# Turning the second norm's sixteen blocks by transposing DMAs, with products at the start and w_pool's turn moved

**Trace summary.** The page is one execution under the profiler, slowest core; times in us unless marked ns, Lnnn a source line. Parts: engine busy times, 40 slices in busy tenths (PEclk is TensorE's granted clock), DMA queues, the critical chain, the costliest instruction groups (busy, mean ns, idle before and its releaser), DMA issues.

```text
span 699.6 us, 11587 instructions; the slowest of 8 cores (696.1 to 699.6 us)
## 1 busy us (share of the span) xinstructions
PE 675.2 (97%) x3704; PEld 322.3 (46%) x3704; DVE 446.3 (64%) x595; ACT 323.7 (46%) x631; POOL 190.1 (27%) x286
## 2 busy tenths in 40 slices
PE   2999899999999999999999999999999999999996
PEld 1454445444455445444444444444444444444442
DVE  4496857866656988888886132247777777733233
ACT  4364646454377666656655120125545545422112
POOL 3278302305101453543433000003434242320000
PEclk9999999999999999999999999999999999999999
DMA  8998636042986988864346033225444533002421
GB/s 189 199 212 226 186 135 214 0 162 90 172 271 183 154 148 140 151 107 89 60 68 121 6 135 121 101 110 106 76 78 73 86 65 61 1 3 88 145 99 61
DMA packets 23064, 82.08 MB, mean 117 GB/s; under 512 B 2955, under 2 KB 3467, under 8 KB 22749
## 3 DMA queue, kind: packets, MB, share of 16 engines
q0 software_dynamic: 9504, 35.26, 30.2%
q1 hardware_dynamic: 13357, 45.81, 19.4%
q10 hardware_dynamic: 144, 0.26, 0.1%
HBM read 98.19 MB, written 18.40 MB: 167 GB/s over the span
## 4 chain that ended last, share of the span: by engine, by line
PE 89%; DMA 9%; ACT 1%; POOL 0%; issue 0%; SPq 0%; DVE 0%; DVEq 0%; ACTq 0%; POOLq 0%
PE PS L322 53%; PE PS L404 30%; DMA slots<-w_str 5%; DMA regX<-xp 4%; PE PS L453 2%; PE PS L335 2%; PE PS L486 1%; POOL slots L1103 0%; PE PS L380 0%; SPq L1286 0%; ACT hbuf L556 0%; ACT hbuf L769 0%; ACT slots L780 0%; DVE slots L1048 0%; DVE regY L859 0%
## 5 line engine op out<-in xcount | busy, mean ns | idle before, releaser
L322 PE MATMUL PS<-h2T,slots 128*128 128x512 bf16 x1408 | 307.9, 379 | 0.0
L322 PEld LDWEIGHTS PS<-h2T,slots 128*128 128x128 bf16 x1408 | 136.2, 98 | 160.5
L715 ACT ACTIVATE regZ<-PS,cst_sb 128x1024 f32<-128x1024 f32 x88 | 106.0, 1204 | 124.0 <-PE PS L322 123.7
L993 DVE SCALAR_TENSOR_TENSOR regZ<-PS,cst_sb,regZ 128x1024 f32<-128x1024 f32 x88 | 112.9, 1283 | 51.0 <-ACT regZ L726 19.4
L404 PE MATMUL PS<-regY,regX 128*128 128x512 bf16 x660 | 144.6, 379 | 0.0
L1240 POOL TENSOR_TENSOR regX<-regZ 128x1024 bf16<-128x1024 f32 x44 | 87.7, 1993 | 190.2 <-ACT regZ L731 190.2
L322 PE MATMUL PS<-regY,slots 128*128 128x512 bf16 x512 | 116.8, 384 | 1.5 <-DVE regY L838 1.5
L998 DVE SCALAR_TENSOR_TENSOR regZ<-PS,cst_sb,regZ 128x1024 f32<-128x1024 f32 x88 | 113.0, 1284 | 6.7 <-DVE regZ L993 0.4
L404 PEld LDWEIGHTS PS<-regY,regX 128*128 128x128 bf16 x660 | 64.6, 98 | 79.5
L322 PEld LDWEIGHTS PS<-regY,slots 128*128 128x128 bf16 x512 | 49.5, 99 | 58.0 <-issue 4.5
L556 ACT ACTIVATE hbuf<-slots 128x1024 bf16<-128x1024 f32 x15 | 15.9, 1057 | 118.6 <-DVE slots L1032 118.6
(11 more groups left out here) (121 smaller groups left out, 486.3 us busy)
## 6 DMA issues: line engine op xcount, KB each, us to landing
slots<-w_str POOLq DMA_DIRECT2D x52, 512.0 KB, 6.4
regX<-xp SPq DMA_DIRECT2D x32, 512.0 KB, 5.0
x1d<-regX SPq DMA_DIRECT2D x16, 512.0 KB, 2.9
slots<-x1d SPq DMA_DIRECT2D x16, 512.0 KB, 3.3
yp<-slots SPq DMA_DIRECT2D x15, 512.0 KB, 2.8
regY<-w_down POOLq DMA_DIRECT2D x11, 512.0 KB, 7.1
regX<-w_out POOLq DMA_DIRECT2D x2, 1024.0 KB, 20.5
stf_sb<-st_ffn SPq DMA_DIRECT2D x1, 704.0 KB, 6.0
```

Of the source, the lines that this page charges most:

```text
L322: ins = e.matmul(out, lhsT=w[:, k, half * 128:(half + 1) * 128], rhs=rhsT[:, k, cols], start=k == 0, stop=k == 7)
L715: e.activation(out=t[:, h, 2:1026], in_=unit(where("up", H, j, h)), func=AF.Identity, scale=cc(C_FW + 3 * c), bias=cc(C_FB + c)).then_inc( ...
L993: e.scalar_tensor_tensor(out=t[:, h, 1:1025], in0=unit(u), scalar=cc(C_FW + 3 * c + 1), in1=t[:, h, 1:1025], op0=ALU.mult, op1=ALU.add).th ...
```

**Starting point.**

| what | value |
|---|---|
| median of 3 runs | 700.8 us (700.53 to 700.94) |
| profiled execution, its time / span of its slowest core | 701.29 us / 699.6 us |
| spans of the eight cores | 696.1 to 699.6 us |
| busy: TensorE / VectorE / ScalarE / GpSimd | 675.2 / 446.3 / 323.7 / 190.1 us |
| granted TensorE clock, mean of the core | 0.996 |
| DMA, mean | 117 GB/s, 82.08 MB in all |

**Computes.**

```python
def _layer(x, ...):
    h = _rmsnorm(x, norm_mix)
    proj = h @ w_in                                      # -> u | gb | gc | v, 512 wide each
    d = trailing means of u over 2/4/8/16 tokens, minus u
    a = einsum(d, w_pool) * pool_scale
    b = gb * causal_dwconv3(gc * v)
    x = x + concat([a, b]) @ w_out
    h = _rmsnorm(x, norm_ffn)                            # the second norm
    up = causal_dwconv3(h @ w_up) + bias                 # 2 x 2816 wide
    val, gate = up[..., :D_FF], up[..., D_FF:]
    x = x + (silu(gate) * val) @ w_down
y = _rmsnorm(x, norm_final)                              # D_MODEL = 1024, SEQ = 2048, 8 prompts
```

**Change tried.** The sixteen turns of the `h` blocks leave TensorE. SyncE issues one transposing DMA a block from `HB` into `h2T`, with three new semaphores `l_turn`, and VectorE multiplies by the weight in place in `h2T`. VectorE's multiplications stand at other places in its order than before, and a buffer of `HB` comes free when its DMA has landed. Two smaller edits go with it: TensorE runs 40 products of the identity with itself before the first transposes and 10 after each of the four, into a bank that nobody reads; and `w_pool` is turned and scaled one pair of columns earlier in in_proj(1).

```diff
--- before.py
+++ after.py
@@ -227,6 +227,7 @@
         l_slot = [sig(f"l_slot{i}", 16) for i in range(8)]
         l_xn = [sig(f"l_xn{i}", 16) for i in range(3)]
         l_xr = [sig(f"l_xr{i}", 16) for i in range(4)]
+        l_turn = [sig(f"l_turn{i}", 16) for i in range(3)]
         l_xd = [sig(f"l_xd{i}", 16) for i in range(NXD)]
         spilled = [sig(f"spilled{i}", 16) for i in range(4)]
         stored = [sig(f"stored{i}", 16) for i in range(NXD)]
@@ -317,6 +318,11 @@
                 emptied[u] = event
                 free.append(u)
 
+            def warm(n):
+
+                for _ in range(n):
+                    e.matmul(bank(4)[:, 0:128], lhsT=ident[:, :], rhs=ident[:, :], start=True, stop=True)
+
             def feat(w, half, rhsT, cols, out):
                 for k in range(8):
                     ins = e.matmul(out, lhsT=w[:, k, half * 128:(half + 1) * 128], rhs=rhsT[:, k, cols],
@@ -328,7 +334,7 @@
                 n = rows_of(name)
                 hb = normed(name)
                 placed[("turn", name)] = b
-                e.wait_ge(*(h_scaled if name[0] == "h" and name != "hs" else scaled)(name))
+                e.wait_ge(*scaled(name))
                 if ("turn", b) in emptied:
                     e.wait_ge(*emptied["turn", b])
                 for k in range(8):
@@ -388,12 +394,10 @@
                     if t == 0:
                         in_small(p)
                     if t == 1:
-                        if p == 2:
+                        if p == 1:
                             turn_pool()
                         elif 3 <= p <= 6:
                             fold(p - 3)
-                    if t >= 2 and p < 2:
-                        turn(f"h{t - 2}_{p + 2}", 6 + p)
                     if t < 3 and p in XTURN[t]:
                         i = XTURN[t][p]
                         turn(ahead(t, i), 6 if t == 0 else 6 + i % 2)
@@ -436,10 +440,6 @@
                     out_block(t, i)
                     if t == 0 and i == 1:
                         out_small()
-                    if i >= 2:
-                        turn(f"h{t}_{i - 2}", 6 + i % 2)
-                    elif t == 3:
-                        turn(f"h2_{i + 2}", 6 + i % 2)
                 if t == 0:
                     turn("hs", 6)
 
@@ -473,8 +473,6 @@
                         give(u, f_tap2(H, j, half))
                         if H == 0 and (half == 0 or j == 0) and j + 1 < NFF:
                             up_small(j + (j + half > 0))
-                    if H == 0 and j < 2:
-                        turn(f"h3_{j + 2}", 6)
 
             def down_part(H, i, u, ks):
                 return token_block(lambda k: actT[:, k, i * 128:(i + 1) * 128], 128, w_down_sb, ks, 0, NFF - 1, u)
@@ -516,8 +514,10 @@
                         give(u, added_s("d"))
 
             e.wait_ge(*made_ident())
+            warm(40)
             for i in range(4):
                 turn(f"x0_{i}", 6 + i % 2)
+                warm(10)
             in_proj(0)
             in_proj(1)
             out_proj(0)
@@ -540,7 +540,8 @@
                     e.wait_ge(*turned_ps("x0s"))
                 elif name[0] in "xh" and name not in ("x0s", "x0_3") and seq(name) >= 3:
                     m = seq(name) - 3
-                    e.wait_ge(*turned_ps(f"{name[0]}{m // 4}_{m % 4}"))
+                    before = f"{name[0]}{m // 4}_{m % 4}"
+                    e.wait_ge(*(turned_ps if name[0] == "x" else l_turn[m % 3])(before))
                 elif name[0] == "y" and name != "ys":
                     m = seq(name) - 2
                     if m >= 0:
@@ -652,6 +653,8 @@
 
             def in_proj(t):
                 for p, pair in enumerate(PAIRS):
+                    if t == 1 and p == 2:
+                        wp_scaled()
                     if t < 3 and p in XSTAT[t]:
                         stats_x(ahead(t, XSTAT[t][p]))
                     if pair[0][0] == "u":
@@ -659,9 +662,7 @@
                     elif pair[0][0] == "gc":
                         post_gcv(t, p)
                     if t == 1:
-                        if p == 2:
-                            wp_scaled()
-                        elif 3 <= p <= 6:
+                        if 3 <= p <= 6:
                             fold(p - 3)
 
             def out_proj(t):
@@ -707,7 +708,8 @@
                     if q >= NTP:
                         e.wait_ge(*act_new((q - NTP) // NFF, (q - NTP) % NFF))
                     elif q == 2:
-                        e.wait_ge(*turned_ps("h3_3"))
+                        e.wait_ge(*l_turn[0]("h3_3"))
+                        e.wait_ge(*l_turn[1]("h3_1"))
                     else:
                         e.wait_ge(*out_sm())
                         e.wait_ge(*stored_states(1))
@@ -831,9 +833,12 @@
                         if t >= 2 and i == 0:
                             e.wait_ge(*in_mm(t - 2, "gb", 3))
                     else:
-                        if name == "h0_0":
-                            e.wait_ge(*d_new_s(0))
                         to = h2T[:, :, seq(name) * 128:(seq(name) + 1) * 128]
+                if name[0] == "h" and name != "hs":
+                    e.wait_ge(*l_turn[seq(name) % 3](name))
+                    e.tensor_tensor(out=to, in0=to, in1=cst_sb[:, g:g + 8].unsqueeze(2).to_broadcast([128, 8, n]),
+                                    op=ALU.mult).then_inc(*turned.now(name))
+                    return
                 e.wait_ge(*turned_ps(name))
                 e.tensor_tensor(out=to, in0=tr(where("turn", name))[:, :, 0:n],
                                 in1=cst_sb[:, g:g + 8].unsqueeze(2).to_broadcast([128, 8, n]),
@@ -932,8 +937,8 @@
                         cv(t, p)
                     elif p == 7:
                         gate(t, p)
-                    if t >= 2 and p < 2:
-                        turn(f"h{t - 2}_{p + 2}")
+                    if t >= 2 and p in (0, 1, 3):
+                        turn(f"h{t - 2}_{(1, 2, 0, 3)[p]}")
                     if t < 3 and p in XTURN[t]:
                         turn(ahead(t, XTURN[t][p]))
                     if p == 5:
@@ -966,10 +971,10 @@
             def out_proj(t):
                 for i in range(4):
                     add_out(t, i)
-                    if i >= 2:
-                        turn(f"h{t}_{i - 2}")
-                    elif t == 3:
-                        turn(f"h2_{i + 2}")
+                    if t < 3 and i == 3:
+                        turn(f"h{t}_0")
+                    elif t == 3 and i < 3:
+                        turn(f"h2_{i + 1}")
                     invert(f"h{t}_{i}")
                     if t == 0 and i == 1:
                         add_small("o")
@@ -1002,8 +1007,8 @@
                 for j in range(NFF):
                     if H == 0 and j == 0:
                         small_taps(0)
-                    if H == 0 and j in (1, 2):
-                        turn(f"h3_{j + 1}")
+                    if H == 0 and 1 <= j <= 4:
+                        turn(f"h3_{j - 1}")
                     up_taps(H, j, 0)
                     if H == 0 and 0 < j < NFF - 1:
                         small_taps(j + 1)
@@ -1299,6 +1304,15 @@
                 n = 4 * t + i
                 e.dma_start(out=x1d[n * 128:(n + 1) * 128, :], in_=xr[i]).then_inc(*spilled[i].now(t))
 
+            def turn(t, i):
+
+                n = 4 * t + i
+                name = f"h{t}_{i}"
+                if n == 0:
+                    e.wait_ge(*d_new_s(0))
+                e.wait_ge(*h_scaled(name))
+                e.dma_start_transpose(out=h2T[:, :, n * 128:(n + 1) * 128], in_=HB[n % 3]).then_inc(*l_turn[n % 3].now(name))
+
             def load_xd(m):
                 if m < NXD:
                     e.wait_ge(*in_mm(3, *PAIRS[m][1]))
@@ -1345,8 +1359,11 @@
             for t in range(4):
                 for i in range(4):
                     spill(t, i)
+                    if i > 0:
+                        turn(t, i - 1)
                     if t < 3 and i > 0:
                         load_xr(t + 1, i - 1)
+                turn(t, 3)
                 if t < 3:
                     load_xr(t + 1, 3)
                 if t == 0:
```

**Forecast.** TensorE, busy 97% of the span, was taken to bound the kernel: 700.8 less 7.0 for the turns, less 3.0 for w_pool, plus 0.5 for VectorE, about 691 us, range 686.5 to 698.

**Outcome.** The edit hardly moved the run time (+0.24%).

The changed kernel takes 702.4 us (701.8 to 703.8) against 700.9 us of the kernel before in the same sessions: 1.0024 times as long, with a 95% interval of 1.0015 to 1.0033. It is slower by a quarter of a per cent, where 691 us was forecast. The profiled execution's slowest core spans 700.5 us, its fastest 694.8 us; before, the cores lay between 696.1 and 699.6 us. Core by core, four are shorter than before, three longer and one the same, and the slowest sets the time.

A forecast was written before the change was run, and what follows sets the result against it.

The forecast's parts named there:

- 0.44 us of TensorE each, 16 times, 7.0 us: Between a block's transposes and the next block's products: sixteen turns leave TensorE, each freeing 0.44 us, 7.0 us off the time.
- so mostly it should be there: Turned blocks: a 512 KB spill lands in 2.9 us, VectorE asks about 7.8 us after issue, so 256 KB mostly landed.
- The time on the other side: about 715 us: out_proj(2) and out_proj(3): transposing DMAs of 7 us or more, queued on SyncE, slow eight blocks 3 us each; slower, chance 0.11.
- VectorE's 0.5 us at up_proj: Start of up_proj: VectorE has two more multiplications where it has little slack, adding 0.5 us.
- up to 4 us, of which I count 3: First fold: turning w_pool a pair earlier removes the 2.38 us wait for ScalarE and most of 1.7 us slow products.
- I count nothing: Products at the start lift the clock, freeing 1.4 us, counted as none: TensorE waits longer for x at 66.43 us.

**Why the prediction was wrong.**

The main cause: the turns left TensorE as forecast, but ScalarE cannot norm a block before the DMA has read the block three before out of the same buffer, and those DMAs landed 6.2 us after their issue in the middle and up to 8.6 us on the slowest core (medians of 5.1 to 6.2 us by core), in place of the 3 us or so that had been assumed. On the four slowest cores ScalarE ended the last norm of out_proj(3) no earlier than before the change (0 to 2.2 us later), so TensorE, which came to up_proj 3 us earlier on the median core and 5 us on the slowest, waited 0.3 to 3.6 us for it, and on the three slowest cores its clock then fell to the lower of its two levels for part of the next products (sixteen took 4.84 to 5.83 us in place of 3.62, and the granted clock from 216 to 226.5 us was 0.67 to 0.84); core 7 waited 3.26 us and kept its clock.

With six buffers instead of three, and nothing else changed but the waits that go with them, the kernel took 698.6 us against 702.4 us (0.9971 and 1.0024 of the kernel before), and no core's clock fell there any more (granted 1.00 from 205 to 232 us). A second loss, of 3.0 us on the slowest core, lay in in_proj(2), where TensorE waited for VectorE. On the slowest core the two losses, 9.3 us against a kernel that had only lost the turns, are more than the 7.0 us won, and so the time rose.

- **"0.44 us of TensorE each, 16 times, 7.0 us".** Right as a mechanism and in size: out_proj(2) and out_proj(3), with six turns, went from 30.30 to 27.63 us on the median core, 0.44 us a turn. It was wrong to take it for time. Of the 7.0 us, 5.3 us showed up in four stretches. In in_proj(2) and at the start of up_proj the stretches were 3.4 and 3.2 us longer on the median core than with the turns merely gone, together 6.6 us; on the slowest core 3.0 and 6.3 us.
- **"so mostly it should be there": the step that failed.** This said that a turned block lands before it is wanted. A block of 256 KB was priced from a spill of 512 KB that landed in 2.9 us, and held against VectorE, which was to ask 7.8 us after the issue. Both halves were off. The landing took 6.2 us, and issuing one turn held SyncE's queue for 2.1 to 2.2 us where a spill took 0.32 us, so that VectorE asked for the blocks of out_proj(2) 4.5 to 6.6 us after their issue on the slowest core; the spills slowed from 2.9 to 5.9 us. And the taker with the least slack was not VectorE but ScalarE, through the reuse of three buffers: the diff changes that very wait, and it was not followed. Moving VectorE's multiplications out of out_proj(2) and out_proj(3) changed nothing (702.3 us).
- **"The time on the other side: about 715 us".** This was the way to be slower: DMAs of 7 us or more, one after another, slow the eight blocks of out_proj(2) and out_proj(3). It named the right place, SyncE's queue among spills and loads, where the DMAs landed after 6.1 us in the middle and 8.6 us at most, but had the blocks themselves slowed. They were not: TensorE ran them at full pace, and the delay came out once, behind them, as ScalarE's lateness. Its chance of 0.11 was too low for a cost that no row showed.
- **VectorE's 0.5 us at up_proj.** Put at the wrong place: TensorE does wait 0.44 to 0.66 us for VectorE there on five cores, but before VectorE's first multiplication of up_proj. VectorE's cost was in in_proj(2): its multiplication of a fourth block stood ahead of a scaling that TensorE needs, and took 2.04 us instead of 1.22. With that one multiplication moved, the waits there fell from 2.5 to 0.9 us on the median core, and the stretch from 33.0 to 30.7 us.
- **Two stalls in a row.** Mending in_proj(2) alone, by that moved multiplication, gave next to nothing (702.0 us; 1.0009 of the kernel before against 1.0024, with intervals that overlap): TensorE was 1.9 us earlier and waited longer at up_proj, 3.6 us on the median core in place of 2.3. With six buffers as well, the time was 697.2 us, 0.9953 of the kernel before (0.9939 to 0.9968). So two edits against the stalls turn the same transposing DMAs into a gain, of 3 us and not of 7.
- **"up to 4 us, of which I count 3" for w_pool.** Wrong, and with the turns' wait the other term that failed: with only the products at the start and the earlier turn of `w_pool` the kernel took 700.6 us, 0.9994 of the kernel before (0.9983 to 1.0005). The wait of 2.38 us was that of core 0 in one execution; the other seven cores had 0 to 1.35 us there. In the changed kernel, with `w_pool` turned earlier, TensorE waits 0.7 to 1.6 us for VectorE at the second fold on seven of the eight cores, and out_proj(0) begins at 89.1 us against 89.35 us.
- **"I count nothing" for the products at the start.** Right: eight products went from 3.29 to 1.89 us (core 0 before, core 5 after), and no time came of it; on these cores TensorE waits 1.8 us for the scaling of a block of x at 42.7 us, where it waited 0.5 us before.

Not settled: 0.4 us in the long rest of the kernel (458.7 to 459.1 us), which every variant with transposing DMAs has, and of which the kernel with only the products at the start and `w_pool`'s turn moved shows half; and whether VectorE's own waits for DMAs, 5.75 us in out_proj(2) and out_proj(3), are what holds ScalarE on the slowest core with both stalls mended, where TensorE still waits 2.1 us. The trace suggests it; no run tried it.

The Trainium skill, "Advanced Engine Details and Errata", section "X-Bar Transpose (TRN2)", says that transposing DMAs on this chip are as fast as ordinary ones. This case's trace does not agree, by landing times on a busy queue: in the changed kernel 256 KB turned took 6.2 us to land in the middle and 3.1 us at best, about as long as an ordinary write of twice the bytes on the same queue (5.9 and 2.6 us; 2.9 us in the middle before the change).

**What to carry to other kernels.**

When work moves from a full engine to a DMA, list everything that the DMA's end releases, the reuse of its source buffer first, and give each taker the landing time of a loaded queue and not that of the nearest plain transfer. An engine behind the full one must become earlier too: look for the place where the two meet next, because a gain lasts only as far as that. Size a wait from all the cores and not from one, and expect that the first of two stalls in a row, mended alone, gives next to nothing.

**What the runs showed of the hardware.**

A transposing DMA of 128x1024 in bf16, from SBUF to SBUF, held the issuing queue of the slowest core for 2.1 to 2.2 us in the middle and 3.6 us at most; a plain write of twice the bytes took 0.32 us in the kernel before and 0.35 us beside them. It cost many small packets: from 13,357 to 30,253 on that queue over the kernel, 1,056 for each block, and the packets under 512 B grew by just as many. In out_proj(2) and out_proj(3) the 16 DMA engines were at 9 tenths or more nearly throughout, as the second line shows for 180 to 225 us after; the first, of the same time before, shows that they were well used there already. The landing of a spill in the same stretch went from 3.6 to 6.1 us (slowest core of each):

```profile
DMA  9999999998155899589989099930640191689899
...
DMA  9999999999999999999899999999996999966089
...
x1d<-regX SPq DMA_DIRECT2D x8, 512.0 KB, 6.1
...
h2T<-regZ SPq DMA_TRANSPOSE x5, 6.1
```

VectorE's multiplication took 1.21 us when it read PSUM, and 1.22 us in place in SBUF, but 1.77 to 2.08 us for the four of sixteen on the slowest core that ran while GpSimd was summing; the PSUM form kept its 1.21 us beside the same sums. The Trainium skill, "SBUF — State Buffer", section "SBUF: two separate sides", says that a VectorE instruction with two SBUF inputs and a GpSimd instruction that reads SBUF contend for a shared pair of SBUF ports, which the first to start holds for its whole instruction while the other stands; the four slow ones agree with that.
